# When the second layer's sums of weight blocks are made: beside the first layer's blocks, or behind the second and third norms

**Trace summary.** The page is one execution under the profiler, slowest core; times in us unless marked ns, Lnnn a source line. Parts: engine busy times, 40 slices in busy tenths (PEclk is TensorE's granted clock), DMA queues, the critical chain, the costliest instruction groups (busy, mean ns, idle before and its releaser), DMA issues.

```text
span 1383.8 us, 24827 instructions
## 1 busy us (share of the span) xinstructions
PE 1355.9 (98%) x9860; PEld 1328.8 (96%) x9860; DVE 956.1 (69%) x1499; ACT 718.7 (52%) x1129; POOL 137.7 (10%) x146
## 2 busy tenths in 40 slices
PE   7999999999999999999999999999999999999996
PEld 7999999999999999899999999999999999999996
DVE  5657565665778557753886778888884588458865
ACT  5443544453565345632764577755752467236734
POOL 0020111100330000000000230021400000000002
PEclk9999999999999999999999999999999999999998
DMA  8265687859749899995555221223123455335512
GB/s 312 62 230 186 139 201 194 235 111 289 208 166 210 246 264 259 274 255 140 161 160 167 76 63 61 77 62 107 47 80 92 126 161 177 97 115 161 168 62 85
DMA packets 80900, 217.47 MB, mean 157 GB/s; under 512 B 6929, under 2 KB 9233, under 8 KB 80529
## 3 DMA queue, kind: packets, MB, share of 16 engines
q1 hardware_dynamic: 52704, 138.95, 30.6%
q0 software_dynamic: 27648, 76.03, 22.9%
q10 hardware_dynamic: 432, 0.91, 0.2%
HBM read 208.23 MB, written 74.74 MB: 204 GB/s over the span
## 4 chain that ended last, share of the span: by engine, by line
PE 81%; DVE 8%; DMA 6%; ACT 4%; issue 2%; SPq 0%; DVEq 0%; ACTq 0%
PE PS L782 24%; PE PS L783 24%; PE PS L784 24%; DMA raw<-weights 4%; DMA raw<-weight_sums 2%; PE PS L951 1%; DVE wlo L1599 1%; PE PS L960 1%; DVE Y L1892 1%; PE PS L966 1%; PE PS L910 1%; DVE Y L1880 1%; PE PS L931 1%; ACT whi L1131 1%; DVE S L2221 1%
## 5 line engine op out<-in xcount | busy, mean ns | idle before, releaser
L782 PE MATMUL PS<-xhi,whi 128*128 128x296 f32 (+1 forms) x1536 | 470.3, 306 | 7.9 <-DVE wlo L1605 7.6
L783 PE MATMUL PS<-xlo,whi 128*128 128x296 f32 (+1 forms) x1536 | 458.7, 299 | 0.0
L784 PE MATMUL PS<-xhi,wlo 128*128 128x296 f32 (+1 forms) x1536 | 458.3, 298 | 0.0
L1131 ACT ACTIVATE whi<-raw 128x1024 fp32r<-128x1024 f32 (+2 forms) x256 | 253.4, 993 | 205.8 <-PE PS L784 181.2
L1599 DVE TENSOR_TENSOR wlo<-raw,whi 128x1024 fp32r<-128x1024 f32 (+2 forms) x256 | 294.1, 1152 | 74.5 <-ACT whi L1131 65.2
L782 PEld LDWEIGHTS PS<-xhi,whi 128*128 128x128 f32 x1536 | 290.8, 189 | 11.4 <-issue 8.1
L783 PEld LDWEIGHTS PS<-xlo,whi 128*128 128x128 f32 x1536 | 291.3, 190 | 1.4
L784 PEld LDWEIGHTS PS<-xhi,wlo 128*128 128x128 f32 x1536 | 290.3, 189 | 0.0
L782 PE MATMUL PS<-hhi,whi 128*128 128x296 f32 (+2 forms) x864 | 258.1, 299 | 0.4 <-DVE Y L1817 0.4
L783 PE MATMUL PS<-hlo,whi 128*128 128x296 f32 (+2 forms) x864 | 256.9, 297 | 0.0
L784 PE MATMUL PS<-hhi,wlo 128*128 128x296 f32 (+2 forms) x864 | 256.2, 297 | 0.0
(11 more groups left out here) (268 smaller groups left out, 1672.7 us busy)
## 6 DMA issues: line engine op xcount, KB each, us to landing
raw<-weights SPq DMA_DIRECT2D x118, 512.0 KB, 4.2
weight_sums<-weights POOLq DMA_DIRECT2D x24, 2048.0 KB, 16.9
raw<-weights SPq DMA_DIRECT2D x100, 256.0 KB, 3.8
weight_sums<-weight_sums POOLq DMA_DIRECT2D x8, 2048.0 KB, 12.0
raw<-weight_sums SPq DMA_DIRECT2D x64, 256.0 KB, 3.5
raw<-weight_sums SPq DMA_DIRECT2D x32, 512.0 KB, 4.2
raw<-weights SPq DMA_DIRECT2D x16, 384.0 KB, 3.1
Y<-xT SPq DMA_DIRECT2D x8, 296.0 KB, 10.5
```

Source lines behind the costliest of these rows:

```text
L782: pe.matmul(dst, wh, h, start=first, stop=False, skip_group_check=onto)
L783: pe.matmul(dst, wh, lo, start=False, stop=False, skip_group_check=onto)
L784: return pe.matmul(dst, wl, h, start=False, stop=last, skip_group_check=onto)
L1131: act.activation(high(u, i)[:, 0:n], raw_of(u, i), ACT.Copy).then_inc(w_hi, 1)
```

**Old kernel.**

| what | value |
|---|---|
| time, median | 1386.44 us |
| profiled execution, its time | 1385.61 us |
| its span | 1383.8 us |
| TensorE busy (matmul) | 1355.9 us, 98% |
| VectorE, ScalarE, GpSimd busy | 956.1, 718.7, 137.7 us |
| granted TensorE clock, mean | 0.997 |
| first, second and third norm begin on GpSimd | 370.0, 784.9, 962.1 us |
| first load of a sum, first layer | 473.8 us |
| first load of a sum, second layer | 1061.7 us |
| transfers of sums from weights, issue to landing | 24 of 2 MB, median 16.9 us |
| transfers of sums from sums | 8 of 2 MB, median 12.0 us |

**Computes.**

```python
for layer in range(DEPTH):                     # DEPTH = 2
    if layer % 2 == 0:
        m, s_ret, s_hgrn = _mixer_ret_hgrn(x, pos, segments, s_ret, s_hgrn, layer, p)
    else:
        m, h_lru, buf_lru = _mixer_rglru(x, h_lru, buf_lru, p)
    x = _layernorm(DEEPNORM_ALPHA * x + m, p['ln_mix_g'][layer], p['ln_mix_b'][layer])
    f, nb = _conv_ffn(x, buf_ffn[layer], p['w_ffn_up'][layer], ...)
    x = _layernorm(DEEPNORM_ALPHA * x + f, p['ln_ffn_g'][layer], p['ln_ffn_b'][layer])

def _conv_ffn(x, buf, w_up, conv_w, conv_b, w_down):
    u, v = jnp.split(x @ w_up, 2, axis=-1)     # w_up: 1024 x 5632
    uc, new_buf = _causal_dwconv(u, buf, conv_w, conv_b)
    h = jax.nn.gelu(uc) * v
    return h @ w_down, new_buf                 # w_down: 2816 x 1024
```

**Patch.** The loop that has groups 2 and 3 made no longer stands behind the first norm. Group 2 is made behind the second norm (beside the second layer's mixer), and group 3 behind the third (beside the first blocks of the second layer's feed-forward part). The transfers themselves, their order within a group and their waits stay as they were.

```diff
                 for m in range(KT):
                     low_row(ln, 1, m)
-                if ln == 0:
-                    for group in range(2, 4):
-                        for step in range(len(SUM_STEPS)):
-                            sum_step(group, step)
+                if ln:
+                    for step in range(len(SUM_STEPS)):
+                        sum_step(1 + ln, step)
             for i in range(3):
                 for of_square in (False, True):
                     add_second_half(3, i, of_square)
```

**Outcome.** Faster: a run takes 0.5% less time than it did.

The kernel after takes 1378.84 us, median of four runs (1378.04 to 1379.93). The kernel before, run beside it, takes 1386.07 us (1384.88 to 1386.45). The ratio is 0.995, 95% interval 0.9933 to 0.9967: faster by 7.2 us, or 0.5%. 1381.8 us was predicted, with 1380.2 us as the low end, so the gain is larger than the range allowed.

The account below looks back on a forecast made before the run. The prediction took TensorE to bound the kernel, with gain only where it waits: 5.15 us of idle time removed, some 0.5 us given back, 1386.44 - 4.6 = 1381.8 us, range 1380.2 to 1385.2.

Parts of the forecast that it names:

- the idle time read as the price of the stall: Beside the first layer's summed blocks: 3.24 + 1.91 = 5.15 us of TensorE idle time would be removed.
- the prediction's 0.5 us lost again elsewhere: Behind the third norm, where the later group's end meets the first summed blocks: some 0.5 us given back, up to 1.
- The group placed beside the second layer's single units: Later group behind the third norm, 988 to 1083 us: DMA share 0.28, TensorE full, no stall expected there.
- The prediction's way to a slower kernel: Moved steps stretch, GpSimd some 16 us late for third norm's rows, mixer's loads wait: about 1390 us; slower by over 0.2%: 0.07.

Follow-up runs that it names:

- a second execution: The kernel before, unedited, profiled once more on another chip than the four edited kernels: 1379.08 us.
- a third execution: The kernel before, unedited, profiled again on that other chip: 1380.74 us.

**Why the prediction was right in kind and wrong in size.**

**The cause.** Pairs are row blocks of a feed-forward part that are multiplied two at a time and need sums of weight blocks beside the weights; single units, the first blocks of each part, need none. In the kernel before, the second layer's later group of sums was made while TensorE worked through the first layer's pairs. Pairs load more: once no sums run there, 158 GB/s beside pairs at a DMA share of 0.51, against 80 GB/s at 0.27 beside single units. A group of sums added 153 GB/s and a share of 0.58 to the single units (233 less 80, 0.85 less 0.27). Both together would be some 310 GB/s and a share of 1.09, an estimate from these figures; the engines moved 262 GB/s at 1.00. So a 256 KB weight load took 8.6 us to land instead of 3.5. ScalarE, which rounds the weights, waited 15.6 us for late loads (none after the change) and VectorE 17.1 us for ScalarE (7.6 after). The rows that these two make for the pairs came late behind that work, and TensorE waited 5.0 us for them (none after); the chain of work that ended last goes from the late loads over ScalarE to TensorE. With the sums gone from there, that stage took 407.72 us instead of 414.93. With only this group moved, and the other left beside the first layer's single units, the stage took 407.70 us and the kernel 1378.04 us, where the kernel before had a median of 1384.46 us on that chip. With a spare copy of the same transfers put beside the second layer's pairs the kernel took 1382.98 us, and that layer's stage 404.80 us instead of 399.85. So the stall comes from the meeting of the two streams, and neither from one group's own transfers nor from the first layer alone.

The Trainium skill ("DMA: Bandwidth & Descriptors", section "Issuing engines are not separate DMA queues") says that transfers begun by different engines run on the same 16 DMA engines and interleave. The trace fits that: SyncE's loads slow from 3.5 to 8.6 us when GpSimd's transfers run.

**What failed: the idle time read as the price of the stall.** The prediction took TensorE's idle time beside the first layer's pairs, from its busy time for matmuls (74.76 of 78 us, then 68.09 of 70), for what the stage would become shorter by: 3.24 + 1.91 = 5.15 us. This term of its sum was too small: the stage became 7.21 us shorter. A matmul's record is 0.30 us long while the next starts 0.136 us after it, so busy time counts the tail of the record as work in each gap. The timeline of TensorE in the kernel before, at one of the gaps:

```profile
539.15 0.30 PE L783 MATMUL PS<-xlo,whi 128*128 128x296 f32 x1
539.28 0.30 PE L784 MATMUL PS<-xhi,wlo 128*128 128x296 f32 x1
540.45 0.40 PE L782 MATMUL PS<-XT,whi 128*128 128x296 f32 x1 [0.87 <-ACT S L1352]
540.69 0.31 PE L783 MATMUL PS<-XT,whi 128*128 128x296 f32 x1
```

0.87 us are shown as idle; from start to start it is 1.17 us where 0.14 would do, and the next start comes after 0.24: some 1.13 us lost. Two other readings of the same windows had nearly the right price. Busy time of TensorE's weight loads (PEld) is 73.53 of 78 and 67.50 of 70 us, together 6.97 us short. And 1038 matmuls in these 148 us, at the 96 us for 706 of the slice ahead of them, should take 141.1 us: 6.9 lost. With 6.97 in place of 5.15, and the prediction's 0.5 us lost again elsewhere, the sum would have come to 1380.0 us, 1.1 us above the 1378.84 measured.

The Trainium skill ("Perfetto Trace Analysis", section "Tensor Engine Instruction (MATMUL, LD_WEIGHTS)") says that the end of a TensorE instruction is estimated by the profiler, not observed. The trace fits that: records of 0.30 us start every 0.136 us.

In every profiled execution that stalled beside pairs, the shortfall of the weight loads and the lengthening of the stage agree to 0.3 us:

| kernel and place | 256 KB weight load, median us | PEld short by, us | stage longer than without sums, us |
|---|---|---|---|
| after, first layer's pairs | 3.5 | 0 | 0 (407.72) |
| before, a second execution | 7.1 | 1.01 | 1.04 |
| before, a third execution | 8.0 | 1.99 | 2.09 |
| before | 8.6 | 6.97 | 7.21 |
| after, second layer's pairs | 3.5 | 0 | 0 (399.85) |
| after, with ten plain copies of 2 MB beside them | 7.2 | 2.25 | 2.38 |
| after, with a spare copy of the group beside them | 7.2 | 4.70 | 4.95 |

**What the range left out.** It took one execution's stall as the stall. By luck that did not decide the outcome: the four runs of the kernel before that were compared (1384.88 to 1386.45 us) lie close to the profiled one (1385.61). But the kernel before spread from 1378.29 to 1386.85 us over 28 runs on one chip, and took 1378.77 to 1380.74 us in three on another. Three executions of it were profiled, at 1379.08, 1380.74 and 1385.61 us; less the lengthening of the stage these times are 1378.04, 1378.65 and 1378.40 us, so nearly all of their difference is this stall. If that holds for the others too, the change removes a stall of 0 to some 8 us, 7.2 us where before and after were compared. On the chip with the three short runs the kernel after was not run; from these times I would expect 1 to 2 us or nothing there. What makes the stall longer in one execution than in another is not settled: the median landing grows from 7.1 to 8.6 us in the three executions of the kernel before, but at the same 7.2 us plain copies and the spare group cost 2.25 and 4.70 us.

**What held.** The place and the way of the gain: TensorE's stall beside the first layer's pairs is gone. The group placed beside the second layer's single units is free: 95 of 95 us busy at a DMA share of 0.87. GpSimd was not late. The prediction's way to a slower kernel, some 1390 us, was that the moved transfers take so long that GpSimd comes late to rows needed by the third norm; but the last transfer of the group beside the mixer was issued at 898.09 us, and GpSimd still idled 19.85 us before that work.

**What was put in the wrong place.** The prediction expected 0.5 us of the gain to be lost again where the end of the later group meets the second layer's first pairs; that stage grew by 0.07 us, although the DMA engines are at a share of 1.00 there and TensorE is full:

```profile
1077.00:1097.00 20.00, 20.00 (x152) 20.00 (x151) 11.86 (x18) 10.13 (x19) 0.00 (x0) 1.00 1.00 253
```

It was the mixer that grew, by 0.67 us, beside the earlier group: TensorE's longest wait there, for VectorE, grew from 1.6 to 2.2 us. Before and after:

```profile
PE PS L1097 <- DVE Y L2194: 1.6, 1, 1.6
```

```profile
PE PS L1096 <- DVE Y L2193: 2.2, 1, 2.2
```

With that group left beside the first layer's single units, the mixer's stage went back to 177.14 us. Moving it was thus not needed for the gain. Its price differs by execution: with a group beside the mixer the stage took 177.31 and 177.35 us in the two kernels with added transfers later on, and 179.26 us with the two groups exchanged, where the granted clock fell to 0.50 behind a wait of 1.95 us. That fall cost some 1.7 us, an estimate from the clock of the windows there.

**What to carry to other kernels.**

Place background transfers by the sum of both streams, stage by stage: here they were free where the loads alone held the DMA engines at a share of 0.27 and both together at 0.85, and dear where the loads alone held them at 0.51 and both together at 1.00. Price a TensorE stall by the starts of its matmuls, or by the busy time of its weight loads, and not by busy time of overlapping matmul records. Where a stall comes from contention, one execution tells that it exists but not how long it usually is; take several runs, and read their spread as part of the cost.

**What the runs showed of the hardware.**

An accumulating transfer between DRAM tensors holds the DMA engines longer for the same bytes than a plain copy does. In the kernel after, while a group was made behind the third norm (windows over one transfer each, with the weight loads that ran beside it; the first two are plain, the last two accumulate):

```profile
982.00:991.00 9.00, 9.00 (x70) 9.00 (x69) 6.58 (x11) 6.65 (x15) 0.32 (x1) 1.00 0.89 319
994.00:1002.00 8.00, 8.00 (x62) 8.00 (x61) 6.63 (x11) 4.26 (x10) 0.18 (x1) 1.00 0.86 314
1005.00:1018.00 13.00, 13.00 (x100) 13.00 (x99) 11.39 (x18) 7.82 (x14) 0.10 (x1) 1.00 1.02 214
1022.00:1034.00 12.00, 12.00 (x92) 12.00 (x91) 9.81 (x15) 5.70 (x12) 0.00 (x0) 1.00 1.04 200
```

With plain copies the engines move 314 to 319 GB/s at a share of 0.86 to 0.89, with accumulating transfers 200 to 214 at 1.02 to 1.04. I had not expected either that the same program would differ by 8.6 us from execution to execution on one chip, with the shortest run and one of the longest (1378.29 and 1386.5 us) at the same mean granted clock of 0.998.
